# Prompt attention: the place of one step of the top-k choice at the end of a group of heads

## What was changed

In a turn that has both a step of the choice and the scaling of a group, one of the unit's `k` steps used to stand between the unit's maximum and the scaling, and the remaining `k - 1` behind the scaling. After the change all `k` steps stand behind it. Such turns are unit 1 of (M,1), (D,1), (M,2), (D,2), (M,3) and (D,3); `k` is 2 in the M groups and 1 in the D groups. The instructions themselves, their sizes and number, are the same.

```diff
                     if units[i] in rounds:
                         of, k = rounds[units[i]]
 
-                        now = 1 if p["norm"] else k
-                        choose(of, now, i == starts[of], i == ends[of] and now == k)
+                        if not p["norm"]:
+                            choose(of, k, i == starts[of], i == ends[of])
                 if p["norm"]:
                     kind, t = p["norm"]
...
                 if i < n:
-                    if p["norm"] and units[i] in rounds and now < k:
-                        choose(of, k - now, False, i == ends[of])
+                    if p["norm"] and units[i] in rounds:
+                        choose(of, k, i == starts[of], i == ends[of])
                     if units[i] in STEP_UNITS:
                         sample_step(e, T, S, nsround[0])
```

## The computation

```python
def _mix_prompt(h, mw):
    ...
    top_k = min(TOPK_MAX, t // 4)                      # 132 of up to 528 keys
    o_a = _dsa_attend(a_q, i_q, i_w, q_pos, dsa_row[..., A_KV:], gather_kv, top_k)   # "D": 8 heads x 64
    o_lat = _mla_attend(q_lat, q_pe, q_pos, mla_row[..., :KV_LORA], mla_row[..., KV_LORA:])  # "M": 8 heads x 128
    return _merge(o_a, o_lat, w_uv_l, w_o_l), dsa_row, mla_row

# _dsa_attend, for a block of queries: the top_k keys by the indexer's score alone are attended to
    score = jnp.einsum('bqh,bqhk->bqk', wi, jax.nn.relu(dots))
    score = jnp.where(key_pos <= pb[..., None], score, -jnp.inf)
    _, sel = lax.top_k(score, top_k)
    ...
    p = jax.nn.softmax(s, axis=-1)
    return jnp.einsum('bqhk,bqkd->bqhd', p.astype(v.dtype), v)
```

## Where the time went without the edit

| what | value |
|---|---|
| median of 3 runs | 2985.23 us (2978.44 to 2985.39) |
| profiled execution, its own time | 2990.98 us |
| its span | 2989.3 us |
| mean granted TensorE clock | 0.98 |
| TensorE (PE) busy | 2803.2 us (94%) |
| VectorE (DVE) busy | 1876.0 us (63%) |
| ScalarE (ACT) busy | 1284.5 us (43%) |
| GpSimd (POOL) busy | 1126.8 us (38%) |

### One profiled run, no edit

How to read it: one execution, slowest core, us unless ns; L and a number is a source line. 1 busy time by engine, 2 the same in 40 slices (tenths; PEclk the granted TensorE clock), 3 DMA queues, 4 the chain that set the end, 5 groups by cost and what they waited for, 6 DMA issues and landing times. The chain is left out here.

```text
span 2989.3 us, 47747 instructions
## 1 busy us (share of the span) xinstructions
PE 2803.2 (94%) x17282; PEld 2387.1 (80%) x17298; DVE 1876.0 (63%) x2776; ACT 1284.5 (43%) x2369; POOL 1126.8 (38%) x846
## 2 busy tenths in 40 slices
PE   8999999888898899999999999997888989999997
PEld 8999879655566789998699987785656667999975
DVE  6765374579773377663696754635887644877536
ACT  4554243454443345542455533335544432555423
POOL 3555431240122045556255563312401130555543
PEclk9999999999899999999999999999998999999999
DMA  4333442300123313334433334413001233133344
GB/s 125 98 84 106 141 157 68 141 1 1 71 74 137 117 29 98 85 101 140 162 87 89 98 120 141 149 35 141 1 18 63 98 122 99 43 98 89 108 141 144
DMA packets 239770, 285.62 MB, mean 96 GB/s; under 512 B 12480, under 2 KB 205552, under 8 KB 233472
## 3 DMA queue, kind: packets, MB, share of 16 engines
q1 hardware_dynamic: 232704, 220.61, 24.1%
q0 software_dynamic: 6912, 62.92, 5.7%
HBM read 279.33 MB, written 3.88 MB: 95 GB/s over the span
## 5 line engine op out<-in xcount | busy, mean ns | idle before, releaser
L165 DVE TENSOR_TENSOR wlo<-raw,whi 128x1024 fp32r<-128x1024 f32 (+2 forms) x206 | 295.3, 1435 | 357.2 <-ACT whi L157 356.4
L157 ACT ACTIVATE whi<-raw 128x1024 fp32r<-128x1024 f32 (+2 forms) x206 | 215.2, 1047 | 464.0 <-PE ps L174 455.2
L936 PE MATMUL ps<-xth,pwh 128*128 128x296 f32 x1280 | 382.4, 299 | 4.4 <-ACT up L744 2.4
L938 PE MATMUL ps<-xth,pwl 128*128 128x296 f32 x1280 | 382.1, 299 | 0.0
L937 PE MATMUL ps<-xtl,pwh 128*128 128x296 f32 x1280 | 380.9, 298 | 0.0
L172 PE MATMUL ps<-whi,hth 128*128 128x512 f32 (+1 forms) x880 | 350.1, 398 | 9.3 <-DVE wlo L165 9.2
L174 PE MATMUL ps<-whi,htl 128*128 128x512 f32 (+1 forms) x880 | 347.0, 394 | 0.0
L173 PE MATMUL ps<-wlo,hth 128*128 128x512 f32 (+1 forms) x880 | 346.8, 394 | 0.0
L628 DVE TENSOR_TENSOR pwl<-wsum,pwh 128x512 fp32r<-128x512 f32 x240 | 182.8, 762 | 187.2 <-ACT pwh L624 183.8
L628 DVE TENSOR_TENSOR pwl<-raw,pwh 128x512 fp32r<-128x512 f32 x320 | 268.2, 840 | 11.8 <-ACT pwh L624 11.7
L878 POOL TENSOR_TENSOR wsum<-raw 128x512 f32<-128x512 f32 x80 | 104.2, 1303 | 443.2 <-DVE pwl L628 381.8
(11 more groups left out here) (462 smaller groups left out, 7176.4 us busy)
## 6 DMA issues: line engine op xcount, KB each, us to landing
raw<-in_ffn_w_in SPq DMA_DIRECT2D x176, 512.0 KB, 4.9
raw<-in_ffn_w_out SPq DMA_DIRECT2D x176, 512.0 KB, 3.4
raw<-in_w_o SPq DMA_DIRECT2D x16, 512.0 KB, 5.6
raw<-in_w_in SPq DMA_DIRECT2D x16, 507.0 KB, 3.7
gb<-in_ln_g SPq DMA_DIRECT2D x6, 512.0 KB, 5.4
gb<-in_ln_b SPq DMA_DIRECT2D x6, 512.0 KB, 6.8
raw<-in_w_in SPq DMA_DIRECT2D x8, 338.0 KB, 3.8
x<-in_x_prompt SPq DMA_DIRECT2D x3, 512.0 KB, 7.1
```

What stands on the lines that cost most here:

```text
L157: e.activation(dst, T.raw[:, s, 0:width], ACT.Copy).then_inc(S.hi_done, 1)
L165: e.tensor_tensor(w_lo, T.raw[:, s, 0:width], w_hi.bitcast(F32), ALU.subtract).then_inc(S.split_done, 1)
L936: e.matmul(out, w_hi, block_b(0, q, k), start=k == 0 and opens, stop=False, skip_group_check=not opens)
L938: mm = e.matmul(out, w_lo, block_b(0, q, k), start=False, stop=k == K2 - 1, skip_group_check=not opens)
```

## Expected

VectorE was taken to set the pace where the change acts. From 2985.23 us, about 1 us of TensorE's 10.8 us wait at the scaling was kept and near nothing lost, giving 2984.3 us, no change, range 2977.5 to 2988.

## On the chip

The edit hardly moved the run time (+0.21%).

The kernel after took 2989.89 us (median, 2986.14 to 2992.51) against 2982.78 us (2975.83 to 2987.79) of the kernel before, measured beside it: a ratio of 1.0021, interval 1.0011 to 1.0031, or 6.3 us (3.3 to 9.3) slower by that ratio (the two medians stand 7.1 us apart). That is within 0.3%, but slower, and above the range. The forecast had started from 2985.23 us, the median of three runs; over the 11 runs the kernel before stands at 2982.78 us.

A forecast was written before the change was run, and what follows sets the result against it.

The forecast's parts named there:

- VectorE sets the pace: First layer's block, where the change acts: VectorE busy 36.01 and 38.72 us of two 40 us stretches, TensorE 32.77 and 35.47.
- What TensorE saves at the scaling it gives back one unit later: Group ends: scaling starts about 1.2 us sooner, but the transposes stand some 0.9 us longer for the exponential.
- The 1 us of gain: Where TensorE's queue is long behind the scaling: 0.3 us in a few of 12 places, of 10.8 at most.
- VectorE's own sum between two units' maxima stays the same: At the group ends, the next maximum still starts at 681.75 with the exponential after it; no change in that distance.
- The way to slower: Sooner scaling stands for the last unit's values; 15 us if exposed at all 12 places, near none expected; chance 0.06.

## Review

### Why the forecast of no change was wrong

The forecast was that moving one step of the choice (on VectorE, a maximum of eight and a replacement) behind a group's reciprocal and scaling would change nothing. The change made the kernel 6.3 us slower (ratio 1.0021, 1.0011 to 1.0031), and it is mainly the three ends in each layer at which a latent group M gives way to a group D that do it: with only these changed the kernel measured 1.0026 and, on another chip, 1.0017, with only the ends D to M changed 1.0009 with an interval across 1. By the estimate below, about two thirds of the loss is a lower granted clock of TensorE and one third is waiting.

The cost has two parts. The first is shown in every trace with these ends changed: at each of them the reciprocal now stands for the last unit's values, a wait that the step of the choice used to cover. The distance between two units' maxima grew by 0.27, 0.21 and 0.51 us, 0.99 us a layer and 2.0 us in all. The second is the granted clock: with the whole change the mean clock over the runs was 0.9805 where that of the kernel before was 0.9822 on the same chip. Runs of the unchanged kernel (84) price this: their spans average 2978.0 us at a clock of 0.984 and 2985.5 us at 0.981, 2.5 us for each 0.001. So 0.0017 are 4.3 us by estimate, and with the waits 6.3 us; the mean span rose by 6.4 us there (2982.6 to 2989.0), and the first measurement was 6.3 us. That these agree to 0.1 us is in part luck: the ratio of the same runs was 1.0016 (1.0003 to 1.0028), and a second set of the unchanged kernel stood 0.0010 from the first in its clock. That the clock is lower at all came back three times: 0.0017 with the whole change, 0.0024 and 0.0016 with the latent ends alone. The price also shows in one stretch: from the maximum of unit 2 in the D group behind the last latent end to the block's last maximum it took 22.11 us at the full clock and 26.5 us at a mean of 0.81. That is 4.4 us for (1 - 0.81) x 2 x 26.5 = 10 us at the half clock.

The Trainium skill, page "TensorE: Matmul & The Clock Gate", section "Terms", puts the penalty of throttled time at about that time x (1 - K/N), with K/N the share of the clock that is let through; at half the clock that would be half of the time. The 4.4 us for 10 us agree roughly, at 0.44.

Point by point:

- "VectorE sets the pace" where the change acts: right for the ends D to M, whose distances stayed, and for the middle of a latent group, where an extra maximum of 0.49 us on VectorE lengthened the block by 0.40 us. It is not so everywhere: the same maximum in the middle of a group D was taken up by slack, and at the latent ends VectorE came to stand for TensorE.
- "What TensorE saves at the scaling it gives back one unit later": right. Its wait there fell from 10.8 to 1.6 us, while before the transposes of the scaled outputs its wait for the turned weights rose from 6.1 to 13.9 us; at the end of the first of these D groups its wait for the exponential rose from 0.53 to 1.60 us with the distance of the maxima unchanged. The 1 us of gain that was added for a few places did not show.
- "VectorE's own sum between two units' maxima stays the same": true of the three ends D to M, false of the three latent ends, where it grew by 2.0 us over both layers. This is the step of the sum that failed. It was read from one end, D to M, where VectorE lagged, and carried over to all six. At the last latent end after the change the values came out at 757.92 and the maximum was over by 757.54. The hole could have been read before the change: the last values ended at 753.52 + 1.15 = 754.67, and the maximum of 0.69 us, begun at 753.60, at 754.29.
- The way to slower was named rightly (the scaling stands for the last unit's values, which the step covered) but thought to be near nothing, and only as the whole step at all places, 15 us. It measured 2.0 us.
- That nothing but the waits could change the time was taken for granted, a term put at nothing without a reason. The larger part of the loss, 4.3 us by the estimate above, is the clock, which the sum had no term for. The 2.0 us of waits alone would have given 2984.8 us, from 2982.78, which the range of 2977.5 to 2988 held; with the clock the kernel took 2989.89 us.

What remains open is how the latent ends lower the clock. One observation fits: at the last of them TensorE's two standstills of 1.16 and 1.57 us turned into a single one of 3.11 us, just where the traces show the clock fall. But with the latent ends alone changed, layer 0 of the trace kept the full clock behind that standstill. Nor do longer waits lower the clock more: with the scaling put ahead of the unit's maximum the waits were about 7 us, the first of the last end's two standstills was 1.96 us, and the clock was only 0.0009 lower. The last latent end alone gave 1.0006 with a clock of 0.9812 against 0.9818, and the other two latent ends alone 1.0002 with 0.9814; the intervals reach to 1.0015 and 1.0011, so the two may add up to what all three gave, or the ends may act together. And the clock fell in that stretch in kernels with the old last end, too, the kernel before among them. That the 3.11 us are the cause is argued, not shown.

### What to carry to other kernels

A short instruction ahead of one that waits for another engine may be filling that wait at no cost. Before it is moved, look at every place of its kind, not one: compare the end of what is waited for with the end of the instruction before it. A reordering can cost more in the granted clock than in waiting (here, by estimate, 4.3 us against 2.0); so read the clock of the runs beside their times, and price a difference by runs of the unchanged kernel at different clocks.

### What the runs showed of the hardware

The same kernel's time follows the mean granted clock closely: in the kernel before, 0.984 went with 2978.0 us and 0.981 with 2985.5 us. The clock fell in the same stretch in some executions and not in others. A second trace of the unchanged kernel has it at 1.00 for all of the 22.11 us behind the last end. The first trace of the kernel before has it at a mean of 0.81 over 26.51 us, of which TensorE was busy 24.49 us. There the clock was at half from 759.4 to 769.7 us (the granted clock stands third from the end of a row):

```profile
758.32:784.83 26.51, 24.49 (x134) 16.36 (x136) 16.19 (x30) 10.55 (x24) 0.00 (x0) 0.81 0.00 1
755.98:759.40 3.42, 1.73 (x14) 1.31 (x12) 3.42 (x5) 0.37 (x1) 0.00 (x0) 1.00 0.00 0
759.40:769.70 10.30, 9.04 (x36) 6.33 (x38) 4.96 (x9) 3.84 (x9) 0.00 (x0) 0.50 0.00 0
769.70:784.83 15.13, 14.90 (x94) 9.73 (x94) 10.15 (x19) 6.34 (x15) 0.00 (x0) 1.00 0.01 2
```

TensorE had stood 1.16 us until 757.35, and the clock fell while it stood the 1.57 us until 760.44. The second trace has standstills of 1.16 and 1.58 us at the same places, and no fall: such standstills alone do not bring it.

So the profiled execution of before happened to be one with much of the lower clock, which is why the two pages looked alike.
